# Short probability chunks of a stick-breaking attention: turned by transposing DMAs instead of identity matmuls, and scores in four PSUM banks

## What was changed

The last chunks of 128, 256 or 384 keys are now transposed by the same kind of DMA as the full chunks; `turn_short` on TensorE, its bank and ScalarE's eviction are gone, and every step waits on `at_in`. Scores rotate through banks 0 to 3.

```diff
-LD, LP, LV = 1, 3, 8
+LV = 8
...
 def landed_turns():
-    n, out = [0] * 8, {}
-    for s in STEPS:
-        if s["n"] == 512:
-            n[s["id"] % 8] += 16
-            out[s["id"]] = n[s["id"] % 8]
-    return out
+    return {s["id"]: 16 * (s["id"] // 8 + 1) for s in STEPS}
...
         if t < N_STEPS:
-            f.add(("z", t), t % 3)
-        for s in turned(t):
-            if s["n"] < 512:
-                f.add(("at", s["id"]), 3)
+            f.add(("z", t), t % 4)
...  # TensorE
-            def turn_short(s):
-                a = At[s["id"] % 5]
-                b, f, d = FL["at", s["id"]]
-                T.wait_ge(sub_done, s["id"] + 1)
-                T.wait_ge(drained[b], d - 1)
-                for q in range(s["n"] // 128):
-                    ins = T.matmul(banks[b][:, q * 128:(q + 1) * 128], lhsT=a[:, q * 128:(q + 1) * 128], rhs=identb[:],
-                                   start=True, stop=True)
-                ins.then_inc(full[b], 1)
...  # values()
-                if n == 512:
-                    T.wait_ge(at_in[t % 8], TURN[t])
-                else:
-                    b, f, d = FL["at", t]
-                    T.wait_ge(drained[b], d)
+                T.wait_ge(at_in[t % 8], TURN[t])
...  # the loop over steps
-                for s in turned(t):
-                    if s["n"] < 512:
-                        turn_short(s)
...  # ScalarE
-                for s in turned(t):
-                    if s["n"] < 512:
-                        b, f, d = FL["at", s["id"]]
-                        A.wait_ge(full[b], f)
-                        if s["id"] >= 8:
-                            A.wait_ge(av_done, s["id"] - 7)
-                        A.activation(out=ATt[s["id"] % 8][:, 0:s["n"]], in_=banks[b][:, 0:s["n"]],
-                                     func=AF.Copy).then_inc(drained[b], 1)
...  # GpSimd, before it writes At[t % 5]
-                    if o["n"] == 512:
-                        G.wait_ge(at_in[o["id"] % 8], TURN[o["id"]])
-                    else:
-                        behind_fill(("at", o["id"]))
+                    G.wait_ge(at_in[o["id"] % 8], TURN[o["id"]])
...  # SyncE
             for s in STEPS:
                 t = s["id"]
-                if s["n"] < 512:
-                    continue
+                n = s["n"]
                 Q.wait_ge(sub_done, t + 1)
                 if t >= 8:
                     Q.wait_ge(av_done, t - 7)
-                Q.dma_start(out=ATt[t % 8][:].rearrange("p (a b) -> p a b", a=4), in_=At[t % 5][:],
+                Q.dma_start(out=ATt[t % 8][:, 0:n].rearrange("p (a b) -> p a b", a=n // 128), in_=At[t % 5][:, 0:n],
                             transpose=True).then_inc(at_in[t % 8], 16)
```

More of the change, by code:

```diff
@@ L90 @@
 ORDER1 = list(range(8, 16)) + list(range(8))
[L93 to L98, removed]
-    return out
-def landed_turns():
-    n, out = [0] * 8, {}
-    for s in STEPS:
-        if s["n"] == 512:
-            n[s["id"] % 8] += 16
-            out[s["id"]] = n[s["id"] % 8]
-    return out
+def landed_turns():
+    return {s["id"]: 16 * (s["id"] // 8 + 1) for s in STEPS}
 def plan_fills():
```

## What the kernel has to compute

```python
def stick_breaking_attention(q, k, v):
    # A[t,s] = beta_ts * prod_{s<j<t}(1-beta_tj), beta = sigmoid(q.k/sqrt(d)), s < t
    for qb in range(s_len // SB_BLOCK):                     # SB_BLOCK = 128
        q0, kend = qb * SB_BLOCK, qb * SB_BLOCK + SB_BLOCK
        z = einsum("bqhd,bkhd->bhqk", q[:, q0:kend], k[:, :kend]) * scale
        mask = s_idx < t_idx
        log_beta = log_sigmoid(z)
        log_1m = where(mask, log_sigmoid(-z), 0.0)
        log_stay = cumsum(log_1m, axis=3, reverse=True) - log_1m
        wts = where(mask, exp(log_beta + log_stay), 0.0)
        outs.append(einsum("bhqk,bkhd->bqhd", wts, v[:, :kend]))

# layer 0
h = rms_norm(x, ln_pre);  q, k, v, u, g = split(h @ w_in)
y = concat([stick_breaking_attention(q, k, v), multiscale_pool(u)]) * silu(g)
x = x + rms_norm(y @ w_out, ln_post)
# layer 1: gated convolutions between projections of the same kind
```

## The kernel as it stood

| | |
|---|---|
| median of 3 runs | 2193.76 us (2193.15 to 2325.22) |
| profiled execution | 2195.45 us; span of the slowest core 2194.4 us, of all cores 2184.3 to 2194.4 |
| TensorE busy over the span | 2136.7 us (97%) |
| VectorE, ScalarE, GpSimd busy | 969.3 (44%), 626.5 (27%), 599.7 us (27%) |
| attention stage | about 255 to 775 us |
| chain that ended last | PE 94%, DMA 3%, DVE 1% |

### Its profile

How to read it: one execution, slowest core, us unless ns; L and a number is a source line. 1 busy time by engine, 2 the same in 40 slices (tenths; PEclk the granted TensorE clock), 3 DMA queues, 4 the chain that set the end, 5 groups by cost and what they waited for, 6 DMA issues and landing times.

```text
span 2194.4 us, 35469 instructions; the slowest of 8 cores (2184.3 to 2194.4 us)
## 1 busy us (share of the span) xinstructions
PE 2136.7 (97%) x12460; PEld 1101.2 (50%) x12460; DVE 969.3 (44%) x1158; ACT 626.5 (29%) x1234; POOL 599.7 (27%) x638
## 2 busy tenths in 40 slices
PE   5999999999988999999999999999999999999998
PEld 3544566666646444444445555544444444444443
DVE  6500277777767567544432222266422222222222
ACT  4511255555544311233331212334000000012221
POOL 0000166666655401133322424400000000003333
PEclk9999999999999999999999999999999999999999
DMA  9531256567655326766653232363421122463444
GB/s 274 124 63 24 21 94 87 91 93 94 94 90 97 57 52 102 158 192 192 192 159 73 53 64 55 62 125 90 93 39 38 36 39 35 77 125 129 153 151 163
DMA packets 202110, 216.61 MB, mean 99 GB/s; under 512 B 162129, under 2 KB 172881, under 8 KB 187985
## 3 DMA queue, kind: packets, MB, share of 16 engines
q1 hardware_dynamic: 180674, 142.52, 25.3%
q0 software_dynamic: 21264, 71.83, 19.9%
HBM read 198.04 MB, written 33.55 MB: 106 GB/s over the span
## 4 chain that ended last, share of the span: by engine, by line
PE 94%; DMA 3%; DVE 1%; issue 0%; ACT 0%; POOL 0%; SPq 0%; DVEq 0%; POOLq 0%; ACTq 0%
PE ps L432 60%; PE ps L696 10%; PE ps L623 10%; PE ps L511 5%; PE ps L642 3%; PE ps L556 3%; PE ps L525 2%; DMA ATt<-At 1%; DVE Cr L974 1%; DMA wg<-w0g 1%; PE ps L583 1%; DMA xq<-x 1%; PE ps L534 1%; PE ps L444 0%; POOL At L1273 0%
## 5 line engine op out<-in xcount | busy, mean ns | idle before, releaser
L432 PE MATMUL ps<-R,w1s 128*128 128x512 bf16 x2048 | 442.2, 379 | 0.0
L1273 POOL TENSOR_TENSOR At<-Cr 128x512 bf16<-128x512 f32 (+3 forms) x320 | 289.0, 912 | 295.2 <-DVE Cr L974 258.5
L432 PE MATMUL ps<-R,wg 128*128 128x512 bf16 x1536 | 338.6, 381 | 0.0
L432 PEld LDWEIGHTS ps<-R,w1s 128*128 128x128 bf16 x2048 | 200.4, 98 | 241.6
L432 PE MATMUL ps<-R,wh 128*128 128x512 bf16 x1024 | 253.4, 381 | 0.1
L432 PEld LDWEIGHTS ps<-R,wg 128*128 128x128 bf16 x1536 | 149.9, 98 | 177.7 <-issue 3.6
L974 DVE TENSOR_TENSOR_SCAN Cr<-ps,Cr,msk 128x512 f32<-128x512 f32 (+2 forms) x192 | 208.0, 1083 | 40.4 <-ACT ps L771 21.7
L432 PE MATMUL ps<-R,w1c 128*128 128x512 bf16 x1024 | 224.5, 379 | 0.1
L771 ACT ACTIVATE ps<-ps 128x512 f32<-128x512 f32 (+3 forms) x320 | 166.0, 522 | 168.9 <-PE ps L525 168.0
L974 DVE TENSOR_TENSOR_SCAN Cr<-ps,msk 128x512 f32<-128x512 f32 (+3 forms) x128 | 142.8, 1118 | 107.1 <-ACT ps L771 91.3
L623 PE MATMUL ps<-R,R 128*128 128x512 bf16 x768 | 168.5, 379 | 0.0
(11 more groups left out here) (132 smaller groups left out, 2032.4 us busy)
## 6 DMA issues: line engine op xcount, KB each, us to landing
xr<-x SPq DMA_DIRECT2D x16, 1024.0 KB, 7.0
x1s<-xr SPq DMA_DIRECT2D x16, 1024.0 KB, 4.9
w1s<-w1s POOLq DMA_DIRECT2D x8, 2048.0 KB, 14.4
xr<-x1s SPq DMA_DIRECT2D x16, 1024.0 KB, 6.7
out<-xr SPq DMA_DIRECT2D x15, 1024.0 KB, 4.7
wh<-w0h POOLq DMA_DIRECT2D x32, 384.0 KB, 5.4
xt<-x SPq DMA_DIRECT2D x8, 1024.0 KB, 14.5
xq<-x SPq DMA_DIRECT2D x8, 1024.0 KB, 16.2
```

The source lines that it names most:

```text
L432: ins = T.matmul(banks[b], lhsT=w[:, dc, c0:c0 + 128], rhs=src[:, dc, tg * 512:(tg + 1) * 512], start=(dc == 0), stop=(dc == 15))
L1273: G.tensor_tensor(out=At[t % 5][:, 0:n], in0=C[:, 512 * c:512 * c + n], in1=C[:, 512 * c + 1:512 * c + 1 + n], op=SUB).then_inc(sub_done, 1)
```

## On the chip

The kernel now needs 0.76% more time.

| | before | after |
|---|---|---|
| median of the undisturbed runs | 2194.2 us | 2209.7 us (2208.9 to 2215.8) |
| ratio, 95% interval | | 1.0076 [1.0051, 1.0101] |
| span of the slowest core, profiled | 2194.4 us | 2207.9 us |
| TensorE, matmuls | 12460 | 12268 |
| transposing DMAs in the attention | 224 | 320 |

The change made the kernel about 0.8% slower. Executions in which one die took over 1% longer than the other at a lower clock are left out of every time given here (two of the five of the kernel after, so the table does not show the median of all five, 2215.77 us), and the cores of such a die are left out of the head lengths marked "four cores".

A forecast was written before the change was run, and what follows sets the result against it. The prediction took TensorE to bound the attention stage: 2193.8 - 11 (identity matmuls) - 1 (fourth scores bank) + 2 (short transposes late beside weight loads) = about 2184 us, range 2174 to 2196 us.

The forecast's parts named there:

- The gain: Attention stage, TensorE's stream: 192 identity matmuls of short chunks at 57 ns leave the time, 11 us removed.
- the fourth scores bank: Attention scores: one more bank adds slack on a wait that costs little, 0 to 3 us, 1 in the sum.
- the queue's budget: SyncE's queue in attention: at 1.175 us a transposing DMA, 40 make 47 us in a head of about 57, below saturation.
- The other side: Attention: queue behind on every weight load, eight heads stall some 3 us each, about 2207 us; slower by over 2%: 0.04.
- The loss term: Attention beside large weight loads: short chunks queue and land late, 0 to 4 us lost, 2 in the sum.

The follow-up runs named there:

- the two base kernels: The kernel before, 2194.2 us, and the same with plain copies for transposing DMAs, full chunks in two pieces and three fulfilled waits, 2201.0 us.
- the first set of runs: Plain copies for transposing DMAs; before, full chunks in three pieces: 2277.3 us; after, all in three: 2441.0, all in one: 2173.4, only short in one: 2312.1.

## Afterwards

### Why the prediction was wrong

The change gave back TensorE's work and lost more of it to a full queue. The main cause of the slowdown is SyncE's issue queue: a transposing DMA held it for about 1.45 us on average, with the two semaphore waits ahead of it and hardly less for one block than for four, and the change put 40 of them on it in each head in place of 28. That is 58 us a head, while TensorE without the identity matmuls needs 56.5 us (measured with plain copies in place of the transposes, where the queue had room). The queue waited for probabilities 90.0 us of 290 in the steady part before and 7.6 us after, so short chunks and the full ones behind them were issued late, and TensorE, busy 289.9 of 290 us before, was busy 280.6 us after.

Point by point:

- **The gain was right.** The forecast counted 192 identity matmuls at 57 ns, 11 us, as leaving TensorE's stream and the time, and 1 us for the fourth scores bank. To see it, both kernels were run with plain copies in place of every transposing DMA: the full chunks at a hold near the true one, and in the kernel after the short chunks at a small one, so that the queue had room. There heads one to six took 56.5 us instead of 58.3 and the whole attention 481.4 instead of 495.4 us: 14 us. That includes what the fourth bank gives; the two were not taken apart.
- **The step that failed was the queue's budget.** The forecast said that one transposing DMA holds the queue 1.175 us, so that 40 make 47 us in a head of about 57 and the queue stays below saturation. The 1.175 us was the median of the issue alone. Left out were the 0.15 us that the queue spends on its two semaphore waits ahead of each issue, and the issues that stretch to 1.5 us and more, which raise the mean issue to 1.30 us. Both stand in the trace of the kernel before: in 310 to 600 us its queue spent 200 us on 139 issues, 1.44 us each. 40 x 1.44 = 58 us would have been over the 57 us of the forecast. Multiplying a median by a count gave 82% load where busy time divided by count gave about 100%.
- **The other side was named, and came, in the main.** The forecast's way to a slower kernel was short transposes that cost a whole issue and more beside the weight loads, the queue behind on every such load, GpSimd waiting for its five buffers, about 2207 us. GpSimd's waits for landing transposes in the attention went from 34.5 to 133.7 us, and the kernel took 2209.7 us. But the queue fell behind without the loads too: it was free for only 7.6 of 290 us, and in that stretch its issues of over 1.5 us were no more frequent beside a load than away from one (10.1% against 13.5%). So that the time came so near 2207 us is partly luck. The forecast named the mechanism but gave it no chance of its own, and its range ended below it, at 2196 us.
- **The loss term was too small, and in the wrong place.** The sum held a loss of 0 to 4 us beside the large loads and none elsewhere. The seventh head lost 0.6 us and the eighth 6.4 us against the kernel before; against the kernel after with copies and room in the queue (66.8 and 75.5 us) they lost 1.2 and 8.1 us. Heads one to six lost 2.6 us each, 16 us, against the same kernel. Together that is 25 us lost and 14 us gained, near the 12 us that the stage grew; rounding and the small difference between the two base kernels (495.4 and 494.3 us) make up the rest.
- **It was not the DMA engines' load.** With the transposes replaced by plain copies and a hold of about 1.5 us for every chunk, the loss came back (523.1 against 495.4 us for the attention) with the DMA engines busy 0.46 of the time; the original, which lost nothing, had them at 0.63. With the same bytes and one issue a chunk, or with only the short chunks' hold cut, it was gone (481.5 and 481.4 us).
- **It was not the four banks, nor waiting on a DMA for a short chunk.** Both are in the kernels with copies that left room in the queue, and these were faster than the kernel before (2173.4 and 2186.3 us against 2194.2).

What stays open: the kernels with copies show that a hold of this size is enough to make the loss, and in the true kernel the queue is seen full. They do not show why some issues stretch (the weight loads do not account for it in 310 to 600 us), since no other arrangement of true transposing DMAs was run, nor how much of the 14 us the fourth bank brought.

### What to carry to other kernels

An issue queue is an engine with a budget: take the time it did not wait, divide it by the number of issues, and multiply that by the new number, before the work of another engine is moved onto it. Work that is cheap on the fullest engine because it is small (57 ns for a block) may cost a fixed hold elsewhere; here 57 to 171 ns of TensorE for a short chunk of one to three blocks were saved at 1.45 us of SyncE. The queue's own waits show how much room is left: 90 us of 290 became 7.6 with 40% more issues, and that could be reckoned from the trace of the kernel before.

### What the runs showed of the hardware that was not expected

The hold of a transposing DMA on SyncE's queue hardly depends on its size: medians of 1.128, 1.167, 1.179 and 1.189 us for one to four blocks of 128 x 128 bf16. The Trainium skill, "DMA: Bandwidth & Descriptors", section "Issuing engines are not separate DMA queues", says that the time to initiate a DMA "is usually small relative to the DMA itself". The trace does not agree for these: 1.19 us of issue stand against 3.0 us in the median from issue to landing, and the issue is what set the rate.

A plain copy of up to 128 x 512 bf16 within SBUF held the queue 0.465 us, and 0.593 us when it followed another at once; most loads and stores of 1 MB in the same kernel took 0.33 us. Three pieces of a chunk therefore cost 1.65 us where 0.99 had been reckoned from those, which spoiled the first set of runs.

Issues of a transposing DMA stretched also where no weight load was in flight: 13% of all took over 1.5 us, and in 310 to 600 us this was no more frequent while a load from GpSimd's queue was in flight (10.1% in both kernels) than otherwise (12.5% before, 13.5% after).

Where the queue kept TensorE waiting longest, its clock was lower too: with a hold of 2.2 us for all 40 chunks of a head TensorE was busy 212 of 290 us, and the granted clock of that stretch was 0.92 in the mean, between its two levels of 1.2 and 2.4 GHz; with room in the queue TensorE was busy 290.00 of 290 us and the clock was 1.00.
